# A decoder trunk on eight cores: value units between key tiles, and another place for the scaling of x

## What was changed

In the main supertiles the eight value units move from behind the key loop to between key tiles 0 to 8, and the output units from steps 6 to 13 to steps 9 to 15 and one behind the loop. The key transposes move to the output-gate units. ScalarE's program follows. GpSimd scales the next x in steps 8 to 15 of the key loop instead of behind it, ahead of the stores; SyncE spreads the loads of that x over four places among the weight loads. In the prefix GpSimd scales two x tiles in each of the first four steps, ahead of the halo copy, instead of one in each of eight steps behind it.

```diff
@@ -630,14 +630,16 @@
                             mix(s - 1, 3)
                         if 2 <= i < 6:
                             merged_T(s - 1, i - 2)
-                        if 6 <= i < 14:
-                            out_unit(s - 1, i - 6)
+                    if 1 <= i < 9:
+                        token_unit("v", s, i - 1, v_ps)
+                    if s > PS and i >= 9:
+                        out_unit(s - 1, i - 9)
+                if s > PS:
+                    out_unit(s - 1, 7)
                 for j in range(8):
-                    token_unit("v", s, j, v_ps)
+                    token_unit("o", s, j, o_ps)
                     if j < 4:
                         key_T(s, j)
-                for j in range(8):
-                    token_unit("o", s, j, o_ps)
                 for j in range(8):
                     token_unit("ga", s, j, ga_ps)
                 for n in range(16):
@@ -1116,19 +1118,21 @@
                     else:
                         if 2 <= i < 6:
                             copy_zT(s - 1, i - 2)
-                        if 6 <= i < 14:
-                            out_copy(s - 1, i - 6)
+                    if 1 <= i < 9:
+                        values(s, i - 1)
+                    if s > PS and i >= 9:
+                        out_copy(s - 1, i - 9)
                     if s == PS or i:
                         silu(*tile_before(s, i))
                     if i % 4 == 3:
                         square(s + 2, i // 4)
                 silu(s, 15)
+                if s > PS:
+                    out_copy(s - 1, 7)
                 for j in range(8):
-                    values(s, j)
+                    out_gate(s, j)
                     if j < 4:
                         key_tok(s, j)
-                for j in range(8):
-                    out_gate(s, j)
                 for j in range(8):
                     gate_sig(s, j, 0)
                 for n in range(16):
@@ -2034,8 +2038,10 @@
                 for i in range(8):
                     n = 8 * s + i
                     halo_out(n)
+                    if i < 4:
+                        scale_x(s + 2, 2 * i)
+                        scale_x(s + 2, 2 * i + 1)
                     halo_in(n + 4)
-                    scale_x(s + 2, i)
                     if i % 4 == 3 and s < 9:
                         g = list(GROUPS)[2 * s + i // 4]
                         src = w_out_v if g[:3] == "out" else w_in_v
@@ -2045,11 +2051,13 @@
                     n = 8 * PS + 16 * (s - PS) + i
                     halo_out(n)
                     halo_in(n + 4)
-                    if s > PS and 7 <= i < 15:
-                        store(s - 1, i - 7)
-                for kc in range(8):
-                    if s > PS:
-                        scale_x(s + 1, kc)
+                    if s > PS and i >= 8:
+                        scale_x(s + 1, i - 8)
+                    if s > PS and i >= 10:
+                        store(s - 1, i - 10)
+                if s > PS:
+                    store(s - 1, 6)
+                    store(s - 1, 7)
                 for j in range(8):
                     gain(s, j)
                 for j in range(8):
@@ -2205,9 +2213,11 @@
                     load_xT(8 * (s + 2) + kc)
             for n in range(NSB, len(stream)):
                 load_group(n)
-                if stream[n][0] == "v1" and PS < stream[n][1]:
-                    for kc in range(8):
-                        load_xT(8 * (stream[n][1] + 1) + kc)
+                g, s = stream[n]
+                s += g[:3] == "out"
+                if PS < s < NS - 1:
+                    for kc in {4: (0, 1), 6: (2, 3), 7: (4, 5), 8: (6, 7)}.get(n - stream.index(("k0", s)), ()):
+                        load_xT(8 * (s + 1) + kc)
             barrier(sp, 0)
 
             sp.dma_start(out=biota[:], in_=biota_d).then_inc(const_in, 16)
```

## The computation

```python
def hybrid_mixer(xn, w_in, b_gate, b_if, conv_w, conv_b, mh_norm_g, sgu_norm_g, w_s, b_s, w_out):
    proj = xn @ w_in
    qk, v, o, i_pre, f_pre, u, sv, gates = jnp.split(proj, SPLIT_POINTS, axis=-1)
    qk = jax.nn.silu(causal_depthwise_conv(qk, conv_w, conv_b))
    q, k = jnp.split(qk, 2, axis=-1)
    ...
    h = mlstm_chunkwise(q.reshape(hd), k.reshape(hd), v.reshape(hd), i_pre + b_i, f_pre + b_f)
    y_a = rmsnorm(h, ...) * jax.nn.sigmoid(o)
    y_b = spatial_gating(u, sv, sgu_norm_g, w_s, b_s)
    g_a, g_b = jnp.split(jax.nn.sigmoid(gates + b_gate), 2, axis=-1)
    return (g_a * y_a + g_b * y_b) @ w_out

x = x + hybrid_mixer(rmsnorm(x, norm_mix_g), ...)      # D = 1024, 4 heads of 256, bf16 matmuls
```

## Baseline

| | us |
|---|---|
| median of 3 runs | 2842.57 (2833.47 to 2914.35) |
| profiled execution, its own time | 2845.27 |
| its span, the slowest core (core 2) | 2844.2 |
| TensorE busy in the span | 1963.9 (69%) |
| VectorE busy | 1212.1 (43%) |
| ScalarE busy | 1136.1 (40%) |
| GpSimd busy | 800.2 (28%) |

### One profiled run, no edit

One profiled execution on the slowest core, in us unless ns is written; L12 is line 12 of the kernel. 1 busy time (PEld: TensorE's weight loads), 2 busy tenths in 40 slices (PEclk: granted clock), 3 DMA queues, 4 the chain that ended last, 5 costly groups with the idle time before them and its releaser, 6 DMA issues.

```text
span 2844.2 us, 42681 instructions; the slowest of 8 cores (2789.5 to 2844.2 us)
## 1 busy us (share of the span) xinstructions
PE 1963.9 (69%) x12518; PEld 1161.9 (41%) x12696; DVE 1212.1 (43%) x2518; ACT 1136.1 (40%) x2042; POOL 800.2 (28%) x999
## 2 busy tenths in 40 slices
PE   1368878787877677687786138983287887878860
PEld 0134444344333233233333017762265555555640
DVE  0255656566577267357455005665011111111127
ACT  1266666666544444343442116541122222222223
POOL 3043333332212321321122000024244444344410
PEclk9688989898998899898898569896698998999985
DMA  8975656524322521522432750007498988988959
GB/s 180 186 145 129 139 123 133 131 90 167 126 90 86 144 105 61 144 107 75 119 106 59 156 141 16 16 16 125 73 174 149 170 163 151 177 171 166 173 153 315
DMA packets 130032, 366.23 MB, mean 129 GB/s; under 512 B 34441, under 2 KB 57353, under 8 KB 107792
## 3 DMA queue, kind: packets, MB, share of 16 engines
q0 software_dynamic: 75552, 165.85, 34.0%
q1 hardware_dynamic: 45040, 164.09, 18.4%
q10 hardware_dynamic: 9216, 33.56, 3.5%
HBM read 567.83 MB, written 98.07 MB: 234 GB/s over the span
## 4 chain that ended last, share of the span: by engine, by line
PE 37%; DMA 24%; DVE 16%; issue 12%; ACT 4%; another core or an unknown queue 3%; POOL 2%; DVEq 1%; SPq 0%; ACTq 0%; POOLq 0%
DMA obuf<-s_ob,s_slots 10%; PE bank L510 9%; PE bank L490 6%; DVE s_cacc L1471 6%; PE bank L860 6%; PE bank L873 4%; DMA s_xTs<-xT_seq 3%; DMA x1s<-s_x1o 3%; PE bank L773 2%; PE bank L723 2%; DMA tab<-s_rec,s_desti 2%; POOL s_xTb L1991 2%; DVE s_Cm L1489 1%; DMA s_Wkv<-w_xkv 1%
## 5 line engine op out<-in xcount | busy, mean ns | idle before, releaser
L510 PE MATMUL bank<-s_wsb,s_xTb 128*128 128x512 bf16 x1492 | 360.5, 392 | 31.2 <-DMA s_wsb<-wst 15.9
L1471 DVE SCALAR_TENSOR_TENSOR s_cacc<-s_pre,s_convw,s_cacc 128x512 f32<-128x512 f32 x480 | 359.9, 750 | 35.1 <-DVE s_cacc L1471 0.9
L860 PE MATMUL bank<-s_xbT,s_wring 128*128 128x256 bf16 x3008 | 339.5, 274 | 2.3 <-ACT s_xbT L1284 1.5
L860 PEld LDWEIGHTS bank<-s_xbT,s_wring 128*128 128x128 bf16 x3008 | 295.7, 98 | 49.1 <-issue 4.1
L873 PE MATMUL bank<-s_wring,s_hgT 128*128 128x512 bf16 x705 | 205.0, 442 | 91.9 <-DVE s_hgT L1918 72.6
L1927 DVE COPY s_ob<-bank 128x512 f32<-128x512 f32 x94 | 65.0, 692 | 435.0 <-DMA obuf<-s_ob,s_slots 251.3
L1991 POOL TENSOR_SCALAR s_xTb<-s_xTs,s_gmix 128x512 bf16<-128x512 f32 x128 | 199.8, 1562 | 131.5 <-DMA s_xTs<-xT_seq 130.9
L510 PEld LDWEIGHTS bank<-s_wsb,s_xTb 128*128 128x128 bf16 x1536 | 147.6, 100 | 202.2 <-issue 52.7
L1461 DVE TENSOR_TENSOR s_pre<-bank,s_rbc 128x512 f32<-128x512 f32 x160 | 110.2, 689 | 269.1 <-PE bank L490 225.1
L510 PE MATMUL bank<-s_Wv,s_xTb 128*128 128x512 bf16 x747 | 188.2, 393 | 36.6 <-ACT s_vw L980 35.2
L958 ACT ACTIVATE s_cacc<-s_pre,s_convb,s_convw 128x512 f32<-128x512 f32 x160 | 129.7, 810 | 195.3 <-DVE s_pre L1461 195.1
(11 more groups left out here) (277 smaller groups left out, 3277.0 us busy)
## 6 DMA issues: line engine op xcount, KB each, us to landing
s_wsb<-wst SPq DMA_DIRECT2D x74, 1024.0 KB, 5.0
s_xt<-xseq ACTq DMA_DIRECT2D x64, 512.0 KB, 4.4
s_xTs<-xT_seq SPq DMA_DIRECT2D x128, 256.0 KB, 3.7
s_wring<-w1r POOLq DMA_DIRECT2D x32, 1024.0 KB
s_wring<-w3r POOLq DMA_DIRECT2D x32, 1024.0 KB
s_wring<-w2r POOLq DMA_DIRECT2D x32, 1024.0 KB
wst<-w_in POOLq DMA_DIRECT2D x16, 1024.0 KB, 12.4
s_wring<-obuf SPq DMA_DIRECT2D x16, 1024.0 KB, 13.7
```

The source lines that it names most:

```text
L510: ins = pe.matmul(bk[:], lhsT=xin(s)[:, kc, c * 128:(c + 1) * 128], rhs=w[:, kc, off:off + 512], start=kc == 0, stop=kc == 7)
L860: ins = pe.matmul(banks[2 * q + m][:, i * CAP:(i + 1) * CAP], lhsT=w[:, kc, fc * 128:(fc + 1) * 128], rhs=xbT[n % 2][:, kc, :], start=kc = ...
L1471: dve.scalar_tensor_tensor(out=cacc[n % 4][:], in0=pre[n % 4][:, j:j + 512], scalar=convw[:, ci, j:j + 1], in1=cacc[n % 4][:], op0=ALU.mul ...
```

## Timing with the edit

Run time went down by 3.3%.

| | before | changed |
|---|---|---|
| median of 6 runs, us | 2888.77 | 2745.41 |
| lowest of 6 runs, us | 2833.47 | 2729.76 |
| ratio | 1 | 0.9668, 95% interval 0.9637 to 0.9698 |
| span of the profiled execution, slowest core | 2844.2 | 2752.1 |

Some executions of either kernel ran some 3% longer with a lower TensorE clock on one die; the ratio leaves them out, and it is the figure to use: 3.3% less, some 94 us. A second series beside fresh runs of the kernel before gave 0.9622 (0.9558 to 0.9686).

What follows compares the result with a forecast made beforehand. It took TensorE as busiest in the prefix and VectorE in the first main key loop. Gains of 75 + 10 + 10 + 18 = 113 us, with 15 kept back for traffic and clock, gave 2745 us, range 2700 to 2795.

Steps and rivals of the forecast that it cites:

- its sum of 113 us: Prefix and main supertiles together: 75 for the prefix wait, 10 for its clock, 10 for the first main supertile, 18 for the others.
- The term for the prefix: Prefix: TensorE's wait for the last scaled x tile goes, 75 of 92 us, plus about 10 us from the clock.
- 75 of 92 us: Prefix, TensorE's gates: 75 of the 92 us wait gained, with VectorE, ScalarE and the two buffers showing up a little behind.
- 10 us to the clock: Prefix, TensorE: about 10 us more because the clock no longer falls in eleven gaps.
- The term for the main supertiles: Main supertiles: value units fill slack between key tiles, about 10 us in the first, 6 net in each other, 18 in all.
- The price of the scale ahead of the stores: Main key loop, output units: a 1.56 us scale before each store in two supertiles costs 5 us each.
- The way to slower: Prefix: bursts of x loads make pairs wait 5.8 us, holding halo copies back 23 us a supertile; near 2920 us; slower 0.02.

## Looking back

### Why the prediction was right, and where its sum was not

The forecast was 2745 us, some 98 us less, from two gains. The measured ratio of 0.9668 is 94 us less. The direction held, and so did the waits that were to go; the sizes of the two terms were both wrong (85 us forecast where 55 came, 28 where 56 came), and it is luck that the errors cancelled. From its sum of 113 us the forecast kept 15 back for traffic and clock. The stages of the profiled execution also add up to 113 us, while the whole kernel gained 94 us in one series and 3.8% in the other; no run shows what takes the difference.

**The cause of the 94 us is two gains of about the same size:** 55 us in the prefix (683.0 to 627.9) and 56 us in the main supertiles (875.6 to 820.0), each of which also came alone when only its half of the change was made (56 and 60 us).

**The prefix half.** The step said that TensorE's wait for the last scaled x tile, 92.5 us in eleven waits, would go, because that scale stood in GpSimd's program behind a halo copy that waits for VectorE's taps. It did: the wait is 2.3 us on core 7 of the changed kernel, where it had been 81.8. The prefix became 55 us shorter (683.0 to 627.9, median of the cores), and the prefix lines alone, put into the kernel before, gave 56 us and a ratio of 0.9856. That it is the order in GpSimd's program, and not the packing of two tiles into a step, is shown by a kernel that moved one line: the single scale of each step ahead of the halo copy. Its prefix took 624.0 us, its ratio was 0.9833.

**The term for the prefix was too large: 85 us forecast, 55 measured.** Two steps of it failed.
- I took 75 of 92 us as gain, allowing little for what stood right behind. On core 7 one wait fell from 81.8 to 2.3 us, but the gate chain's wait for ScalarE's softplus rose from 11.4 to 31.7 us, and a wait of 11.3 us for VectorE's diagonal of norms is new. 79.5 less 31.6 is 48 us, and that core's prefix ended 50 us earlier. The chain behind the gates takes about as long either way: from the end of the gates' matmuls to the matmul that sums the gates (L460) it was 15.6 us before and 16.2 after (core 7, mean of ten supertiles), as ScalarE's softplus stands in its program behind the work for the third key tile. TensorE's units in between filled all but 1.0 us of that time before, when the first of them ran slowly, and all but 3.5 after.
- I gave 10 us to the clock. The slow start after each gap was real. These are TensorE's first units of a supertile, before and then after (start us, length us, and in brackets the idle time ahead):

```profile
544.49 0.99 PE L448 MATMUL bank<-s_Wif,s_xTb 128*128 128x8 bf16 x32 [7.08 <-POOL s_xTb L1991]
545.35 3.57 PE L490 MATMUL bank<-s_xTb,s_Wk 128*128 128x512 bf16 x8
548.71 2.89 PE L510 MATMUL bank<-s_Wv,s_xTb 128*128 128x512 bf16 x8
...
552.30 1.89 PE L490 MATMUL bank<-s_xTb,s_Wk 128*128 128x512 bf16 x8
```

```profile
548.67 0.95 PE L448 MATMUL bank<-s_Wif,s_xTb 128*128 128x8 bf16 x32
549.48 1.89 PE L490 MATMUL bank<-s_xTb,s_Wk 128*128 128x512 bf16 x8
551.26 1.89 PE L510 MATMUL bank<-s_Wv,s_xTb 128*128 128x512 bf16 x8
```

After 7 us without work a unit of eight matmuls takes 3.57 us, near the lower level of 1.2 GHz (the granted clock was 0.52 from 544 to 551 us), and the same unit takes 1.89 us at 2.4 GHz once the gap is gone. The Trainium skill (TensorE: Matmul & The Clock Gate, What's actually happening) says that the throttled clock is the default and activity releases it; these rows agree. Yet the busy time of a supertile hardly fell, from 39.8 to 39.7 us (median of the cores, mean of ten supertiles; 40.1 to 39.0 on core 1, 39.8 to 39.9 on core 7), while the idle time fell from 8.5 to 3.7. The units that start sooner reach the matmul for the gate sums sooner and wait there for the softplus, and it is now behind this wait that the clock is low, before and then after:

```profile
561.23 0.37 PE L460 MATMUL bank<-s_lsp,s_trif 128*128 128x16 f32 x2 [0.97 <-ACT s_lsp L944]
...
563.36 1.89 PE L490 MATMUL bank<-s_xTb,s_Wk 128*128 128x512 bf16 x8
```

```profile
522.73 0.37 PE L460 MATMUL bank<-s_lsp,s_trif 128*128 128x16 f32 x2 [2.67 <-ACT s_lsp L946]
...
524.87 3.58 PE L490 MATMUL bank<-s_xTb,s_Wk 128*128 128x512 bf16 x8
```

From 525 to 528 us the granted clock was 0.50. On core 7 TensorE worked for 6.3 us of a supertile at the lower level before and still does for 5.3. The mean granted clock of a supertile rose from 0.89 to 0.94, mostly because it no longer holds the gaps. So the slow start moved from one gap to another, and of the 10 us next to nothing was left.

**The term for the main supertiles was too small: 28 us forecast, 55.6 measured.** The step was: value units fill VectorE's key loop, 10 us in the first and 6 in each of the other three. The first gave 8 us, near the 10: its key loop grew from 49 to 52.5 us with the values in it (core 7, to the last matmul of its last key tile), and the 25.9 us from that matmul to the output gates fell to 1.5, of which some 13 us came back in the output-gate stage, where the key transposes went and TensorE waits 6.8 us for ScalarE's copy of one. The other three gave 12.5, 14.5 and 17.5 us. Two steps failed there.
- The size of the stage behind the key loop. I read one window of 18 us and took 11 us of work as partly coming back. That window began when value units had already run: on its core the first of them started at 959.3 us and the first output-gate unit at 985.6, so the stage was 26 us long. (TensorE was busy for 9.6 us of the window; 11.5 is GpSimd's. I also took its 18 us without VectorE work for those of the first main supertile, where VectorE in fact stood idle for 29.9 us.) On core 7 the time from the last matmul of the last key tile to gate a was 43.8, 41.9 and 34.5 us in these three supertiles, and it became 34.5, 28.7 and 23.5. The fourth's key loop was also shorter, 65.4 us instead of 78.8 to that matmul (67.4 instead of 76.5 as median of the cores); one of its store-paced output units now stands behind the loop, and no run shows what the rest of this comes from.
- Two terms that the sum did not have. TensorE's waits in key steps 2 to 5, where it transposes the merged tiles of the supertile before, fell from 33.6 to 19.8 us (medians of the cores): they are as many but shorter, as TensorE now has a value unit to do beside each key tile while VectorE makes the tiles. These waits were 19.8 to 20.0 us in every kernel with the value units there and 33.0 or more in every one without. And TensorE's busy time in the four supertiles fell from 658.5 to 642.5 us, with the mean granted clock up from 0.911 to 0.924, for the same work; the forecast had no clock term here. Its idle time fell from 217.0 to 173.5 us; of that, 13.8 us are the merged tiles and 11.6 the waits for weights (12.7 to 1.1).

**The price of the scale ahead of the stores was nearly right.** GpSimd now scales a tile of the next x ahead of each store. I reckoned 5 us of longer output steps in each of two supertiles, and a weight wait that goes in return. With only the place of x changed in the kernel before, the loop took 7 us more and the stage behind 8 us less, ratio 1.0011. What I missed is that this place matters once the value units are in the loop: with them there and x scaled behind the loop, the main supertiles took 830.1 us instead of 820.0, with one wait of 14.5 us on core 7 for weights that stood behind six x loads in SyncE's queue. TensorE's waits for weights were 31.1 us there, where they had been 12.7 before the change: the value stage, which used to hide part of that block, had been moved away.

**The way to slower did not happen.** The step said that bursts of x loads could hold back GpSimd's halo copies, and so the next key tiles. The bursts do make GpSimd wait: 131.2 us for x in the prefix of core 3 with the prefix half alone, where the kernel before had 0.3 us on that core. But a halo copy is due only four tiles later, and no wait of TensorE for it appeared; VectorE's waits for one, 10.9 us before on core 7 (160 to 590 us), were 0.5 in the changed kernel.

### What to carry to other kernels

When an engine waits for the last item of a series, look at what stands ahead of that item in the producer's own program; here one line in front of a copy that waits was worth 1.7% of the kernel. Before the whole wait is booked as gain, list what the other engines finish during it: the next waits are those, here 32 of 80 us, and look where the clock will be low once the gap is elsewhere. And two moves can need each other, though one of them is neutral alone: taking a slack stage away exposes what used to be loaded behind it, here 10 to 15 us.

### What the runs showed of the hardware

In one execution of the changed kernel cores 2 and 3 ran the whole prefix at a mean granted clock of about 0.80, between the two levels of 1.2 and 2.4 GHz, with units of eight matmuls starting 2.10 us apart instead of 1.73, while cores 1 and 6 of the same execution stood at 0.96 and 0.95; TensorE was busy 99% of that time on core 3, and the kernel's span was 2752.1 us instead of 2724.9. In the next execution of the same kernel that was profiled, all cores had 0.93 to 0.96. I had not expected a difference of that size inside one die. It moved, too: from 1940 to 2620 us of the same execution cores 0 and 1 had 0.80 and 0.79, and cores 2 and 3 had 0.90. None of the other seven profiled executions has a stretch at that clock.
